# Expert weights of a mixture-of-experts block split by halves of both matrices instead of by matrix

### What is the reference?

```python
def moe_ffn(h, w_router, router_bias, w_gate, w_up, w_down, ws_gate, ws_up, ws_down):
    gates = route(h, w_router, router_bias)          # (tokens, 64), 8 of them not zero
    g = jnp.einsum('sd,edf->sef', hs, w_gate)
    u = jnp.einsum('sd,edf->sef', hs, w_up)
    act = jax.nn.silu(g) * u * gs[:, :, None]
    routed = jnp.einsum('sef,efd->sd', act, w_down)
    shared = (jax.nn.silu(h @ ws_gate) * (h @ ws_up)) @ ws_down
    return routed + shared
```

### What does the change do?

The steps in which `raw`, `whi` and `wlo` of a block are loaded, copied and subtracted were one matrix each, first gate and then up. Now each step is one half of the channels (`HC = 1024` of 2,048 elements on each partition) of both matrices. A step is loaded by two transfers with half the elements instead of one, which both count on the semaphore of the half. TensorE waits for the first half ahead of `k = 0` and for the second ahead of `k = 4`, where it waited for both ahead of `k = 0`.

```diff
--- before.py
+++ after.py
@@ -56,6 +56,7 @@
 VC = 6
 NO_ROW = TOPK * T
 SLOTS = 2
+HC = 1024
 DC = 512
 
 
@@ -465,13 +466,15 @@
                 sp.dma_start(woraw[:, n % WO_RING], wo_v[:, n // 2, (n % 2) * 512:(n % 2 + 1) * 512])\
                   .then_inc(wo_in[n % WO_RING], 16)
 
-            def load_one(e, s, m_):
-                sp.dma_start(raw[:, s, m_, :], (wg_v, wu_v)[m_][bass.ds(e, 1)].rearrange("e p f -> p (e f)"))\
-                  .then_inc(gu_in[s][m_], 16)
+            def load_half(e, s, half):
+                cols = slice(half * HC, (half + 1) * HC)
+                for m_, w in enumerate((wg_v, wu_v)):
+                    sp.dma_start(raw[:, s, m_, cols], w[bass.ds(e, 1)].rearrange("e p f -> p (e f)")[:, cols])\
+                      .then_inc(gu_in[s][half], 16)
 
             def load_gate_up(e, s):
-                for m_ in range(2):
-                    load_one(e, s, m_)
+                for half in range(2):
+                    load_half(e, s, half)
 
             def load_down(e, s):
                 sp.dma_start(rawd[:, s].rearrange("p k n -> p (k n)"), wd_v[bass.ds(e, 1)].rearrange("e p f -> p (e f)"))\
@@ -501,9 +504,9 @@
             def refill(i, s, e):
 
                 b = num(*after(i, s, -2))
-                for m_ in range(2):
-                    sp.wait_ge(lo_dve, b * 2 + (1 + m_))
-                    load_one(e, s, m_)
+                for half in range(2):
+                    sp.wait_ge(lo_dve, b * 2 + (1 + half))
+                    load_half(e, s, half)
 
             with sp.Fori(2, E // 2) as i:
                 for s in range(SLOTS):
@@ -846,12 +849,13 @@
                 ac.wait_ge(sdn_mm, t + 1)
                 A(ysh[t][:, :], bank(4, 2), ACT.Copy).then_inc(sdn_ev, 1)
 
-            def high(i, s, m_):
-                ac.wait_ge(gu_in[s][m_], i * 16 + 16)
-                if m_ == 0:
+            def high(i, s, half):
+                ac.wait_ge(gu_in[s][half], i * 32 + 32)
+                if half == 0:
                     if not (isinstance(i, int) and i == 0):
                         ac.wait_ge(gu_mm, num(i, s) - 1)
-                A(whi[:, s, m_, :], raw[:, s, m_, :], ACT.Copy).then_inc(hi_ok, 1)
+                cols = slice(half * HC, (half + 1) * HC)
+                A(whi[:, s, :, cols], raw[:, s, :, cols], ACT.Copy).then_inc(hi_ok, 1)
 
             def branch_g(t):
 
@@ -1305,8 +1309,9 @@
             def gate_up(i, s, k0, k1):
                 if k0 == 0:
                     pe.wait_ge(htlo_ok, num(i, s) + 1)
-                    pe.wait_ge(lo_dve, num(i, s) * 2 + 2)
                 for k in range(k0, k1):
+                    if k == 0 or k == KH:
+                        pe.wait_ge(lo_dve, num(i, s) * 2 + 1 + k // KH)
                     hi, lo = whi[:, s, :, k * F:(k + 1) * F], wlo[s][:, :, k * F:(k + 1) * F]
                     out_ = bank(GU_BANK[s])
                     mm(out_, hthi[s][:, k, :], hi, start=(k == 0), stop=False)
@@ -1780,9 +1785,10 @@
                 V.tensor_scalar(idxg[s][:, :], col(destr, b), 3, None, ALU.logical_shift_right)\
                  .then_inc(idx_ok, 1)
 
-            def low(i, s, m_):
-                v.wait_ge(hi_ok, num(i, s) * 2 + (m_ + 1))
-                V.tensor_tensor(wlo[s][:, m_, :], raw[:, s, m_, :], whi[:, s, m_, :].bitcast(F32),
+            def low(i, s, half):
+                v.wait_ge(hi_ok, num(i, s) * 2 + (half + 1))
+                c0, c1 = half * HC, (half + 1) * HC
+                V.tensor_tensor(wlo[s][:, :, c0:c1], raw[:, s, :, c0:c1], whi[:, s, :, c0:c1].bitcast(F32),
                                 ALU.subtract).then_inc(lo_dve, 1)
 
             def times_up(i, s):
```

### What does the profiler show before the change?

The page is one execution under the profiler, slowest core; times in us unless marked ns, Lnnn a source line. Parts: engine busy times, 40 slices in busy tenths (PEclk is TensorE's granted clock), DMA queues, the critical chain, the costliest instruction groups (busy, mean ns, idle before and its releaser), DMA issues.

```text
span 1075.6 us, 15238 instructions
## 1 busy us (share of the span) xinstructions
PE 1024.1 (95%) x4668; PEld 743.9 (69%) x4668; DVE 867.9 (81%) x1412; ACT 645.3 (60%) x743; POOL 294.0 (27%) x220
## 2 busy tenths in 40 slices
PE   4999999899998999999999999999999999999875
PEld 0787776568755777777777777777777777777632
DVE  1669867645777999999999899999989999999447
ACT  5334245742443777787777777777767777877501
POOL 1233221540303432333233223223313323332200
PEclk9899999999999999999999999999999999999989
DMA  9667851212335899999999999999999999998297
GB/s 337 259 247 268 284 181 59 70 33 105 146 148 183 317 377 372 363 381 387 388 384 382 362 362 358 388 373 379 376 349 358 340 356 356 362 368 311 82 400 302
DMA packets 67911, 318.66 MB, mean 296 GB/s; under 512 B 17136, under 2 KB 17648, under 8 KB 40368
## 3 DMA queue, kind: packets, MB, share of 16 engines
q1 hardware_dynamic: 33648, 200.30, 49.2%
q10 hardware_dynamic: 11616, 72.66, 17.8%
q0 software_dynamic: 22624, 45.40, 11.3%
HBM read 317.25 MB, written 39.85 MB: 332 GB/s over the span
## 4 chain that ended last, share of the span: by engine, by line
PE 78%; DMA 12%; DVE 6%; issue 2%; ACT 2%; SPq 0%; POOL 0%; ACTq 0%; DVEq 0%; POOLq 0%
PE ps L1312 11%; PE ps L1314 11%; PE ps L1313 11%; PE ps L1330 10%; PE ps L1336 8%; PE ps L997 8%; PE ps L1087 6%; DMA hg<-h_rows,idxg 6%; DMA yall<-y_rows 4%; PE ps L1189 2%; PE ps L1171 2%; PE ps L1013 2%; PE ps L1138 1%; PE ps L1249 1%; DMA rb<-in_router_bias_dram 1%
## 5 line engine op out<-in xcount | busy, mean ns | idle before, releaser
L1785 DVE TENSOR_TENSOR wlo<-raw,whi 128x2048 fp32r<-128x2048 f32 x136 | 305.1, 2284 | 0.0
L854 ACT ACTIVATE whi<-raw 128x2048 fp32r<-128x2048 f32 x136 | 261.4, 1924 | 0.0
L1312 PE MATMUL ps<-whi,hthi 128*128 128x512 f32 x544 | 224.7, 413 | 0.0
L1314 PE MATMUL ps<-whi,htlo 128*128 128x512 f32 x544 | 213.1, 392 | 0.0
L1313 PE MATMUL ps<-wlo,hthi 128*128 128x512 f32 x544 | 212.9, 391 | 0.0
L627 POOL DMA_INDIRECT y_rows<-ysb,idxs x68 | 68.9, 1013 | 448.4 <-DVE idxg L1780 371.7
L897 ACT ACTIVATE ysb<-ps 128x1024 f32<-128x1024 f32 x68 | 69.7, 1025 | 176.3 <-PE ps L1336 176.3
L619 POOL DMA_INDIRECT hg<-h_rows,idxg x70 | 136.3, 1948 | 70.4 <-DVE idxg L1780 50.1
L1330 PE MATMUL ps<-rawd,actt 128*128 128x512 f32 x272 | 127.8, 592 | 1.4 <-ACT actt L890 1.4
L1314 PEld LDWEIGHTS ps<-whi,htlo 128*128 128x128 f32 x544 | 102.2, 188 | 22.5
L1313 PEld LDWEIGHTS ps<-wlo,hthi 128*128 128x128 f32 x544 | 102.8, 189 | 16.9
(11 more groups left out here) (270 smaller groups left out, 1612.6 us busy)
## 6 DMA issues: line engine op xcount, KB each, us to landing
raw<-in_w_gate_dram SPq DMA_DIRECT2D x68, 1024.0 KB, 11.6
raw<-in_w_up_dram SPq DMA_DIRECT2D x68, 1024.0 KB, 13.3
rawd<-in_w_down_dram ACTq DMA_DIRECT2D x66, 1024.0 KB, 10.2
ada<-in_w_ada_dram SPq DMA_DIRECT2D x24, 1024.0 KB, 8.6
yall<-y_rows SPq DMA_DIRECT2D x8, 2048.0 KB, 22.9
wraw<-in_w_in_dram POOLq DMA_DIRECT2D x8, 1024.0 KB, 5.7
woraw<-in_w_out_dram SPq DMA_DIRECT2D x16, 256.0 KB, 2.9
xs<-in_x_dram SPq DMA_DIRECT2D x4, 512.0 KB, 6.0
```

The costliest lines, as they stand in the source:

```text
L854: A(whi[:, s, m_, :], raw[:, s, m_, :], ACT.Copy).then_inc(hi_ok, 1)
L1312: mm(out_, hthi[s][:, k, :], hi, start=(k == 0), stop=False)
L1314: ins = mm(out_, htlo[s][:, k, :], hi, start=False, stop=(k == KD - 1))
L1785: V.tensor_tensor(wlo[s][:, m_, :], raw[:, s, m_, :], whi[:, s, m_, :].bitcast(F32), ALU.subtract).then_inc(lo_dve, 1)
```

### How fast was the old version?

| | before |
|---|---|
| median of 3 runs | 1076.28 us (1074.7 to 1077.3) |
| profiled execution, its time / span of the trace | 1077.3 us / 1075.6 us |
| TensorE busy (PE) | 1024.1 us, 95% |
| VectorE busy (DVE) | 867.9 us, 81% |
| ScalarE busy (ACT) | 645.3 us, 60% |
| GpSimd busy (POOL) | 294.0 us, 27% |
| granted TensorE clock, mean | 0.982 |
| memory traffic | 318.66 MB, mean 296 GB/s |
| share of the chain that ended last | PE 78%, DMA 12%, DVE 6% |

### What was predicted before the run?

The prediction took TensorE to bound the expert loop. It summed 1076.3 us + 0 for the wait, -1 for gathers and +0.3 for additional issues to 1075.5 us, between 1070 and 1083.

### Did it help?

Run time went up by 0.57%.

The changed kernel takes 1082.01 us (median of 4, 1081.21 to 1083.09) against 1075.93 us for the kernel before (median of 4, 1074.7 to 1077.3). The profiled execution of the changed kernel, 1087.6 us, is not among its four. The ratio is 1.0057 with a 95% interval of 1.0039 to 1.0075, so it is 6.1 us slower.

The account below looks back on a forecast made before the run.

Parts of the forecast that it names:

- the earlier release of TensorE is worth nothing: At TensorE's wait for wlo in the expert loop: about 2.2 us more slack where nothing is waited for, direct gain 0.
- the second half still arrives if shorter runs cost a transfer under 8%: Up matrix load: wanted 14.7 us after issue, lands after 13.6, so 1.1 us of slack covers a cost under 8%.
- it would be worse by 12 us if the runs cost 2% and the queues are full: Rival, weight loads: 0.2 us more for each of some 60 experts, 12 us, so 1088 us; slower had chance 0.25.
- TensorE tolerates a late second half better: At TensorE's start on each expert: needing only wlo's first half, it bears a late second half better; no size given.
- the gathers come sooner and give 1 us: Gathered-row loads, landing after 15.5 us: smaller neighbours may let them through sooner, -1 us in the sum.
- the additional issues cost 0.3 us: Issue of the weight loads, four transfers in place of two for each refill: +0.3 us in the sum.

### Why was the prediction wrong?

The prediction was 1075.5 us, between 1070 and 1083, with 0.32 for faster, 0.43 for no change and 0.25 for slower. The kernel took 1082.0 us where it had taken 1075.9. That is inside the range, but slower by 0.57% (0.39 to 0.75%), the outcome with the least chance.

**The main cause.** The loads of the gate and up matrices now have runs of 4 KB per partition instead of 8 KB, and the transfer engines, 96.3% busy, had next to no time left for the difference. Two 4 KB packets take 318 ns, one 8 KB packet 309, which adds 144 ns of their time to each expert and 9.8 us to the 68 blocks of the loop; 6.1 us of it came out in the kernel's time. The kernel before with nothing but the runs shortened, in the same number of transfers and with all order by matrix, was 0.85% slower (0.56 to 1.15%), 9.2 us. With the runs at 8 KB but four transfers for each expert it was not slower (ratio 0.9975, 0.9959 to 0.9991). And the changed kernel with half of its down loads left out, 14% less traffic, and its gate and up loads split as they are, had no wait for them and took 1073.4 us against 1077.0 for the full kernel before.

**That the earlier release of TensorE is worth nothing: held.** Before, nothing waited for the low part `wlo`. The argument from slack was sound for that half of the change.

**That the second half still arrives if shorter runs cost a transfer under 8%: this step failed.** They cost 2.9%, and the data was late all the same: ScalarE waited 71.8 us in all for `raw` in 570 us of the loop, where it had not waited. VectorE's subtraction came late by that, behind it the activations, and TensorE's matmuls stood still for 5.5 us waiting for them; the loop took 5.8 us longer. The 8% was the slack of the median transfer, 1.1 us of 13.6 us, as if each were alone. But in the kernel before the slowest load of the up matrix already took 14.9 us, and from issue to use a load has about 14.7. With 4 KB runs and nothing else changed in the loads the median stayed (13.4 and 13.2 us) and the slowest went to 18.7. The three queues took 96.3% of the engines' time. In a stream of loads that are issued as fast as buffers come free, a cost of 144 ns for each expert can add up from expert to expert until a load is late; that it does so here is argued from the busy share, and no run follows it load by load. The sum had no term for slower transfers, and the change measured +6.1 us.

The Trainium skill, "Perfetto Trace Analysis", section DMA Optimizations, says that splitting a transfer may help where the engines "are generally idle". The trace agrees as far as it goes: they were 96% busy, and the split did not help. The same section says that larger DMA sizes make better use of the memory, with "2KB → 4KB or 8KB" as its example. Here it was the run and not the transfer that counted: runs of 4 KB instead of 8 KB cost 2.9% for each byte, and transfers of 512 KB instead of 1,024 KB with 8 KB runs cost nothing (ratio 0.9975).

**That it would be worse by 12 us if the runs cost 2% and the queues are full: this was the right mechanism,** named as the strongest way to the other side. Its 0.2 us for each expert, 12 us in all, was too high: it compares with 0.144 us of engine time and 0.086 us in the period of the changed kernel (9.848 to 9.934 us), and with 6.1 us in all. It deserved more than the 0.25 given to slower. The page before showed the transfer engines at 9 tenths or more in nearly every slice of the loop, which was reason enough.

**That TensorE tolerates a late second half better: partly.** In the changed kernel it no longer waited for `wlo`, but VectorE did the late subtraction ahead of the product that TensorE needs after its third step, and TensorE waited there instead, its weight loads 10.0 us and its matmuls 5.5. ScalarE's 71.8 us of waits for `raw` became these 5.5 us. In the kernel with the order by matrix and one transfer with 4 KB runs for each, 26.3 us of such waits became 8.0 us of matmuls waiting for `wlo`, which speaks for the halves. Whether they gave something back in time is not shown: the changed kernel was 0.57% slower (0.39 to 0.75%), and the one with each matrix in two column pieces, with the order by matrix, 0.86% (0.69 to 1.03%), and the intervals overlap. The halves with 8 KB runs weren't tried.

**That the gathers come sooner and give 1 us: the waits went, the gain is not seen.** TensorE's waits for gathered rows fell from 2.4 us to under 0.3, and other waits took their place. In the kernel before with each matrix in two transfers, of the even and of the odd partitions, nothing took their place, and it was 2.7 us faster than before; that the gathers are the reason is not shown. **That the additional issues cost 0.3 us: not seen.** Four transfers with 8 KB runs were no slower.

**Turns between the queues were a rival for the cause, and fell.** If a queue lost its share by having the shorter pieces, cutting the down loads beside it to 4 KB should have given it back. The kernel went to 1092.7 us instead, 1.5% slower than before, in line with 216 ns of additional engine time for each expert. And with the matrices loaded in even and odd partitions, 8 KB runs, the gathers landed after 8.8 us instead of 15.5, and the weights were not late.

### What carries over to other kernels?

Before splitting a load to release its reader sooner, read the busy share of the transfer engines in that stage, and the slowest landing of a load as well as the median. Here, at 96% busy, a split that added 1.5% to the engines' time made loads late that had 1.1 us of slack in the median; at 92% busy, with half of the down loads left out, nothing waited for them. In this kernel the split into even and odd partitions, which keeps the length of the contiguous runs, was harmless, the one that halves it from 8 KB to 4 KB cost 0.57 to 0.86%, and the one into partitions 0 to 63 and 64 to 127 cost 42% with its runs kept. And when a load is late, look down the in-order queue of the engine that it delays: the wait may end up at an operation that never touches the load.

### What did the runs show of the hardware?

The two halves of the partitions, loaded one after the other, did not reach the full rate. The kernel before with each gate and up matrix in two transfers of partitions 0 to 63 and 64 to 127 took 1533.1 us, 42% more; the memory traffic in its profiled execution (1557.9 us) fell from 364 to 210 GB/s with the engines still counted as 99.4% busy, and an 8 KB packet took 595 ns instead of 309. Even and odd partitions, also 64 at a time, took 309 ns and cost nothing. The Trainium skill, "SBUF — State Buffer", section Door 1, says that partitions 0 to 63 are reached through no more ports than 0 to 31, half of all. The near doubling of the packet's time agrees with that, though no run here shows the ports themselves.

A packet took 9 ns and another 75 ns for each 2 KB in these traces: 9 ns for 4 bytes, 84 for 2 KB, 159 for 4 KB and 309 for 8 KB, as medians. These are the times of undelayed packets; with the engines 96% busy the mean of an 8 KB packet was 346 ns.

Neither was it expected that four transfers of 512 KB would be slightly better than two of 1,024 KB at the same length of runs, 0.25% (0.09 to 0.41%). In that kernel's profile the gathers landed after 8.8 us, against 15.5 before, but with 4 KB runs in one transfer for each matrix they landed after 9.4 as well; what brings them sooner stays open.
